# Query and key norm and rope in pairs of tiles, and one merged stage for routing and block tables

## The chip, the cores and the metric

One Trainium2 chip, all 8 of its cores. Each core has a tensor engine (TensorE, PE in the profile), VectorE (DVE), ScalarE (ACT), GpSimd (POOL) and SyncE (SP), which work through their own instruction queues in order and wait for one another on semaphores. All cores run the same program, each on two of the 16 sequences, with nothing exchanged between them. The metric is the device time of the slowest core, in microseconds, lower is better.

## The reference

One layer of an encoder for `x` of 16 x 2048 x 1024:

```python
h = rmsnorm(x, g_mix); proj = h @ w_in            # q k v | conv x B C | memory q | 3 gates
q_a = partial_rope(rmsnorm(q_a, g_qn), cos, sin)  # per head of 64, 12 heads, first 16 columns rotated
k_a = partial_rope(rmsnorm(k_a, g_kn), cos, sin)
# three groups of 4 heads: banded attention at dilation 1, 4, 16, combined by their denominators
# gated short convolution, cross attention into 256 memory rows, sigmoid merge, output projection
x = x + merged @ w_out
h2 = rmsnorm(x, g_ffn)
g_idx = top1(softmax(h2 @ w_rg + b_rg))           # 4 expert groups
e_idx = top2(softmax(expert logits of the group)) # 8 experts each
# weight = p_group * p_expert / sum; assignments sorted by expert, segments padded to blocks
x = x + moe(h2)                                   # down(silu(x@gate) * (x@up)) * weight, added per token
```

## The kernel before

Tokens lie in tiles of 128 on the partitions: 16 tiles per sequence (`NT`), 32 per core. A core handles sequence 0 and then sequence 1 in five stages with a barrier behind each (`barrier`, L370: every engine drains and waits for all five): row norm and transposes, attention, memory and convolution, merge, output projection with router logits. Then come routing, a last barrier, block tables, and the expert stage over 95 blocks of 128 gathered rows.

**Attention** runs three groups of heads one after the other (`bg` = 0 to 5 over both sequences). In each, 16 tiles of query and key are projected (8 matmuls into one PSUM bank each, `PF[n % 4]`), normed, roped and transposed into `qkT`. Only when all 16 are done do the v projections, scores and PV of the group start. The 16 tiles go through in 8 pairs `pr`:

- TensorE: for each pair the two projections (L386), then the transposes of the pair before (L405) into `PB[n % 2]`. A projection waits until the bank's tile of four before has been normed. The transposes wait for the rope (`s_qrot`) and for the copies that free `PB`.
- ScalarE: squares of both tiles (L735), root of both sums (L739), cast of both normed tiles to bf16 `qkb` (L745), then the copies of the pair before from `PB` to `qkT` (L723 and L725).
- VectorE: sums per head (L987), reciprocals (L990), products with the inverse root (L996), gain on the first 16 columns of each head (L1000), four rope products per tile (L1011), difference and sum into `qkb` (L1017, L1018).

**Routing** (one core's 32 tiles at once). VectorE makes group and expert one-hots `oh1`, `oh2` from the logits, their sum `Af` and its bf16 copy `Ab` (L1206). TensorE computes from `Ab` the ranks within each expert for both halves (L616, L619) and then the counts (L622). VectorE meanwhile computes the routing weights `wgt`, waits for all of it, and makes from one-hot and rank the row within the expert's segment and the expert number `eid` (L1218 to L1230). Behind the barrier, `block_tables` clears the six gather buffers `xg` (L1234), works out the blocks per expert (`nbe`, `incl`, `excl`), the expert of each block and from it the weight rows `widx` (L1255 to L1263), and then the row table: for each of 64 columns (tile and choice) a one-hot of the row within its block (L1274) and two of the block number, times token and times weight (L1275, L1277), four buffers deep. A TensorE matmul per column (L628) adds them up. From its result come `roww` and `rowi` (L1280 to L1285).

**Experts**: GpSimd loads weights by `widx` (first four at once), and with `rowi` gathers rows (L1439) and later adds results (L1447); TensorE waits for weights and rows.

Of the kernel before, what the change touches and what calls it, by code (L numbers as in the profile page):

```python
# [98 lines left out]
def build_nc():  # L99
# [80 lines left out]
    sqb = [ar.alloc("sqb%d" % i, [128, 512], F32) for i in range(2)]  # L180
    qkn = [ar.alloc("qkn%d" % i, [128, 8, 64], F32) for i in range(2)]
    qkb = [ar.alloc("qkb%d" % i, [128, 8, 64], BF16) for i in range(4)]
    rp = [ar.alloc("rp%d" % i, [128, 4, 8, 8], F32) for i in range(4)]
    s8 = [ar.alloc("s8%d" % i, [128, 8], F32) for i in range(2)]
# [49 lines left out]
    ar.off = loop_base  # L234
# [5 lines left out]
    tmp4 = ar.alloc("tmp4", [128, 2 * NT, 4, 8], F32)  # L240
# [8 lines left out]
    oh1 = ar.alloc("oh1", [128, 2 * NT, 32], F32)  # L249
    oh2 = ar.alloc("oh2", [128, 2 * NT, 32], F32)  # L250
    Af = ar.alloc("Af", [128, 2 * NT, 32], F32)
    Ab = ar.alloc("Ab", [128, 2 * NT, 32], BF16)
    posb = ar.alloc("posb", [128, 2 * NT, 32], F32)
    prod = ar.alloc("prod", [128, 2 * NT, 32], F32)
    rkf = ar.alloc("rkf", [128, 2 * NT, 2], F32)
    rki = ar.alloc("rki", [128, 2 * NT, 2], I32)
    rkj = ar.alloc("rkj", [128, 2 * NT, 2], I32)

# [10 lines left out]
    eid = ar.alloc("eid", [128, 32, 2], F32)  # L269
    rlo = ar.alloc("rlo", [128, 32, 2], F32)  # L270
    rhi = ar.alloc("rhi", [128, 32, 2], F32)
# [5 lines left out]

    ar = Arena(nc, XT_OFF + 2 * (NSLOT - 1) * WROW, XT_OFF + 2 * NSLOT * WROW)
    j128 = ar.alloc("j128", [128, 32], F32)
    le = ar.alloc("le", [128, 32, 32], F32)  # L280
# [3 lines left out]
    oh64 = ar.alloc("oh64", [128, 64, 32], F32)  # L284
    tb32 = oh64[:, 0:32, :]
    hi64 = ar.alloc("hi64", [128, 64], F32)
    isnew = ar.alloc("isnew", [128, NBLK], F32)
    wrow = ar.alloc("wrow", [128, NBLK], F32)
    ohlo = [ar.alloc("ohlo%d" % i, [128, 128], F32) for i in range(4)]
    rhv = [ar.alloc("rhv%d" % i, [128, 2, NBLK], F32) for i in range(4)]  # L290
    empty = ar.alloc("empty", [128, NBLK], F32)
    rowf = ar.alloc("rowf", [128, NBLK], F32)
    blkE = nc.alloc_sbuf_tensor_at("blkE", [128, NBLK, 32], F32, offset=XT_OFF + 2 * NSLOT * WROW + 24 * KB)
# [19 lines left out]
    s_qg, s_qkb, s_qrp = sem("qk_gained"), sem("qk_cast"), sem("qk_roped_parts")  # L313
# [31 lines left out]
    s_xz, s_hot, s_tab = sem("xg_zeroed"), sem("onehots_built"), sem("row_table_step")  # L345
# [29 lines left out]
    def tensor_program(e):  # L375
# [13 lines left out]
        def attention(b):  # L389
            for g in range(3):  # L390
# [6 lines left out]
                def qk_transposes(pr):  # L397
                    for i in (2 * pr, 2 * pr + 1):
                        n = bg * 16 + i
                        e.wait_ge(s_qrot, 2 * (n + 1))  # L400
                        if n >= 2:
                            e.wait_ge(s_qkT, 2 * (n - 1))
                        qf = qkb[n % 4][:].rearrange("p h d -> p (h d)")
# [6 lines left out]
                for pr in range(8):  # L410
                    for i in (2 * pr, 2 * pr + 1):
# [3 lines left out]
                        if n >= 4:  # L415
                            e.wait_ge(s_qkn, n - 3)
# [35 lines left out]
                e.wait_ge(s_qkn, 16 * (bg + 1))  # L452
# [160 lines left out]
        def routing():  # L613
            e.wait_ge(s_ab, 1)
            for h in range(2):
                e.matmul(PF[h][:], lhsT=utri[:], rhs=Ab[:, h * NT:(h + 1) * NT, :].rearrange("p t e -> p (t e)"), start=True, stop=False)  # L616
                for t in range(h * NT + NT - 1):
                    first = max(t + 1 - h * NT, 0)
                    e.matmul(PF[h][:, first * 32:512], lhsT=ones_b[:], rhs=Ab[:, t, :].unsqueeze(1).to_broadcast([128, NT - first, 32]),  # L619
                             start=False, stop=t == h * NT + NT - 2)  # L620
            for t in range(2 * NT):
                ins = e.matmul(PF[2][:, 0:32], lhsT=ones_b[:], rhs=Ab[:, t, :], start=t == 0, stop=t == 2 * NT - 1)  # L622
            ins.then_inc(s_rmm, 1)

        def row_table():
            for i in range(64):
                e.wait_ge(s_hot, i + 1)
                e.matmul(PF[0][:, 0:2 * NBLK], lhsT=ohlo[i % 4][:], rhs=rhv[i % 4][:].rearrange("p a b -> p (a b)"),  # L628
                         start=i == 0, stop=i == 63).then_inc(s_tab, 1)
# [69 lines left out]
        barrier(e, 2 + NSEQ * NSTAGE)  # L699
# [5 lines left out]
    def scalar_program(e):  # L705
# [9 lines left out]
        def attention(b):  # L715
            for g in range(3):
# [10 lines left out]

                for pr in range(8):
                    n0 = bg * 16 + 2 * pr
                    for p in range(2):  # L730
                        n = n0 + p
                        e.wait_ge(s_qmm, n + 1)
                        if n >= 2:
                            e.wait_ge(s_qss, n - 1)
                        e.activation(out=sqb[p][:], in_=PF[n % 4][:], func=AF.Square).then_inc(s_qsq, 1)  # L735
                    for p in range(2):
                        n = n0 + p
                        e.wait_ge(s_qss, n + 1)
                        e.activation(out=s8[p][:], in_=s8[p][:], func=AF.Sqrt, scale=1.0 / 64, bias=eps_c[:, 0:1]).then_inc(s_qrt, 1)  # L739
                    for p in range(2):  # L740
                        n = n0 + p
                        e.wait_ge(s_qg, n + 1)
                        if n >= 4:
                            e.wait_ge(s_qtr, n - 3)
# [893 lines left out]
```

## Time and profile before

| | us |
|---|---|
| time, median of 3 runs (lowest, highest) | 3013.59 (3012.09, 3017.66) |
| the profiled execution | 3018.16 |
| its span, slowest core (core 3) | 3016.4 |
| spans of all cores | 2970.7 to 3016.4 |
| TensorE busy (matmuls) | 2318.9, 77% |
| VectorE busy | 1354.7, 45% |
| ScalarE busy | 986.3, 33% |
| GpSimd busy | 684.8, 23% |

The profile is one execution, of which the slowest core is shown. Its own time, 3018.16, is 4.6 above the median of the timed runs, so a sum made against it is set off by that. Busy shares are means over stages with different limits: what an edit is worth has to be read within its stage.

### The profile page before, as it was taken

The page shows a single profiled execution, that of the slowest core. Times are in us where ns is not written, and L with a number is a line of the kernel's source. Part 1 is how long each engine was busy: PE and PEld are TensorE (multiplying, and loading weights), DVE is VectorE, ACT ScalarE, POOL GpSimd, SP SyncE. Part 2 cuts the span into 40 slices and gives each one's busy share as a digit, 9 for nine tenths or more (in the row PEclk, how much of TensorE's full clock was granted, in tenths as well). Part 3 has the DMA queues.
Part 4 walks back from the last instruction along what each step waited for, and adds up shares of the span by engine and source line. Part 5 has one row for each costly group of instructions (what it writes and reads, how often), then busy time and mean ns, then how long its engine had stood idle before and what let it go on. Part 6 is the DMA issues. An engine that isn't in the chain of part 4 may idle for free.

```text
span 3016.4 us, 41384 instructions; the slowest of 8 cores (2970.7 to 3016.4 us)
## 1 busy us (share of the span) xinstructions
PE 2318.9 (77%) x12564; PEld 1175.2 (39%) x12564; DVE 1354.7 (45%) x2828; ACT 986.3 (33%) x1929; POOL 684.8 (23%) x719
## 2 busy tenths in 40 slices
PE   2778788899987558777988999773766778667774
PEld 1345434344435424443433444452433334333332
DVE  5677645434434566664543444468421222122221
ACT  3656633422222346655343222230111122111211
POOL 0120000011000012001000100000355566555654
PEclk9788889999997778888999999886988889888887
DMA  6999748368537779986562581743688887988887
GB/s 160 108 112 120 102 66 98 49 85 116 71 55 195 173 140 117 111 107 98 76 87 44 92 116 20 162 153 123 206 201 209 201 208 130 240 194 201 163 196 123
DMA packets 117796, 394.35 MB, mean 131 GB/s; under 512 B 23622, under 2 KB 24646, under 8 KB 112848
## 3 DMA queue, kind: packets, MB, share of 16 engines
q0 software_dynamic: 93408, 328.82, 64.0%
q1 hardware_dynamic: 24176, 62.89, 6.8%
q8 instruction: 110, 1.80, 0.3%
q14 instruction: 102, 0.84, 0.1%
HBM read 659.26 MB, written 175.64 MB: 277 GB/s over the span
## 4 chain that ended last, share of the span: by engine, by line
PE 46%; DMA 23%; issue 11%; DVE 9%; ACT 6%; POOL 2%; POOLq 2%; DVEq 0%; ACTq 0%; SPq 0%
PE pf L386 32%; DMA out<-yt,rowi 17%; PE pb L386 7%; DMA wall<-wst,widx 2%; POOLq L371 2%; DMA xres<-x 2%; DVE s L987 2%; DMA xt<-x 1%; PE pf L628 1%; PE pf L447 1%; ACT qkT L723 1%; ACT qkT L725 1%; PE pf L468 1%; DVE ycv L1080 1%; PE pf L603 1%
## 5 line engine op out<-in xcount | busy, mean ns | idle before, releaser
L386 PE MATMUL pf<-wall,xgT 128*128 128x512 bf16 x1520 | 413.2, 421 | 227.7 <-DMA wall<-wst,widx 224.7
L1447 POOL DMA_INDIRECT out<-yt,rowi x190 | 303.9, 1599 | 311.8 <-DMA out<-yt,rowi 264.7
L386 PE MATMUL pf<-hT,wmg 128*128 128x512 bf16 x1536 | 346.3, 382 | 5.2 <-DVEq L371 5.2
L1299 DVE TENSOR_TENSOR actb<-pf,sa 128x512 bf16<-128x512 f32 x95 | 65.7, 692 | 575.0 <-PE pf L386 569.2
L386 PEld LDWEIGHTS pf<-wall,xgT 128*128 128x128 bf16 x1520 | 153.5, 106 | 428.3 <-issue 315.4
L860 ACT ACTIVATE sg<-pf 128x512 f32<-128x512 f32 x192 | 114.7, 597 | 413.3 <-PE pf L386 404.6
L386 PE MATMUL pf<-hT,wcv 128*128 128x512 bf16 x960 | 230.2, 394 | 3.2 <-DVE memT L951 2.2
L386 PEld LDWEIGHTS pf<-hT,wmg 128*128 128x128 bf16 x1536 | 151.2, 99 | 190.2 <-issue 11.9
L386 PE MATMUL pf<-wqkv,hT 128*128 128x512 bf16 x768 | 205.8, 431 | 19.9 <-POOLq L371 18.6
L894 ACT ACTIVATE sa<-pf 128x512 f32<-128x512 f32 x95 | 56.8, 598 | 458.4 <-PE pf L386 458.4
L386 PE MATMUL pf<-wall,actT 128*128 128x512 bf16 x760 | 179.5, 379 | 1.0 <-ACT actT L900 1.0
L1137 DVE TENSOR_TENSOR mtmp<-pf,sg 128x512 f32<-128x512 f32 x64 | 44.3, 692 | 265.1 <-PE pf L386 261.1
L1374 POOL DMA_DIRECT2D wcv<-w_cv x24 | 13.1, 559 | 624.6 <-PE pb L386 624.6
L1432 POOL DMA_INDIRECT wall<-wst,widx x95 | 100.3, 1056 | 218.9 <-DVE widx L1263 184.0
L1426 POOL DMA_DIRECT2D wst<-w_exp x192 | 100.1, 579 | 203.0 <-DVEq L371 203.0
L386 PEld LDWEIGHTS pf<-hT,wcv 128*128 128x128 bf16 x960 | 95.1, 101 | 117.4 <-issue 18.7
L386 PEld LDWEIGHTS pf<-wqkv,hT 128*128 128x128 bf16 x768 | 93.6, 125 | 114.2 <-issue 65.9
L906 ACT ACTIVATE yt<-pf,roww 128x512 f32<-128x512 f32 x95 | 65.4, 688 | 214.8 <-PE pf L386 176.8
L1378 POOL DMA_DIRECT2D wmg<-w_mg x48 | 26.0, 556 | 481.8 <-PE pf L386 359.9
L386 PE MATMUL pb<-wqkv,hT 128*128 128x256 bf16 (+1 forms) x848 | 128.1, 300 | 6.5 <-ACT qkT L725 6.5
L381 PE MATMUL pb<-ident,hb 128*128 128x128 bf16 x288 | 36.4, 306 | 121.7 <-DVE hb L947 121.7
L386 PE MATMUL pf<-wout,mT 128*128 128x512 bf16 x512 | 124.7, 401 | 5.4 <-DVEq L371 5.4
(232 smaller groups left out, 3846.0 us busy)
## 6 DMA issues: line engine op xcount, KB each, us to landing
wst<-w_exp POOLq DMA_DIRECT2D x192, 512.0 KB, 28.6
xt<-x SPq DMA_DIRECT2D x32, 512.0 KB, 5.2
xres<-x SPq DMA_DIRECT2D x32, 512.0 KB, 4.2
out<-x1t SPq DMA_DIRECT2D x64, 256.0 KB, 2.5
wmg<-w_mg POOLq DMA_DIRECT2D x32, 384.0 KB, 7.0
wqkv<-w_qkv POOLq DMA_DIRECT2D x18, 512.0 KB, 9.5
wcv<-w_cv POOLq DMA_DIRECT2D x24, 384.0 KB, 6.3
h2s<-h2b SPq DMA_DIRECT2D x32, 256.0 KB, 2.5
```

Of the source, the lines that this page charges most:

```text
L371: e.drain().then_inc(s_bar, 1)
L381: ins = e.transpose(out=PB[n % 2][:, k, :], in_=src[:, k * 128:(k + 1) * 128], identity=ident[:])
L386: ins = e.matmul(out, lhsT=lhs(k), rhs=rhs(k), start=k == 0, stop=k == nk - 1)
L860: e.activation(out=sg[j][:], in_=PF[j][:], func=AF.Sigmoid).then_inc(s_sg, 1)
L894: e.activation(out=sa[b % 2][:], in_=PF[0][:], func=AF.Silu).then_inc(s_sil, 1)
L906: e.activation(out=yt[b % NY][:, 0:512], in_=PF[2][:], func=AF.Copy, scale=roww[:, b:b + 1]).then_inc(s_yA, 1)
L987: e.tensor_reduce(out=s8[p][:], in_=sqb[p][:].rearrange("p (h d) -> p h d", h=8), axis=AX.X, op=ALU.add).then_inc(s_qss, 1)
L1137: e.tensor_tensor(out=mtmp[0][:], in0=PF[3][:], in1=sg[0][:], op=ALU.mult).then_inc(s_mg, 1)
L1299: e.tensor_tensor(out=actb[b % 2][:], in0=PF[1][:], in1=sa[b % 2][:], op=ALU.mult).then_inc(s_mul, 1)
L1426: e.dma_start(out=WST[ex * 128:(ex + 1) * 128, c], in_=W_EXP[ex, :, c]).then_inc(s_st, 16)
L1432: e.indirect_dma_start(out=wall[:, q * WROW:(q + 1) * WROW], out_offset=None, in_=WST, in_offset=bass.IndirectOffsetOnAxis(ap=widx[:, b:b ...
L1447: e.indirect_dma_start(out=OUT[h], out_offset=bass.IndirectOffsetOnAxis(ap=rowi[:, b:b + 1], axis=0), in_=yt[b % NY][:, h * 512:(h + 1) * ...
```

## The change

In attention the two tiles of a pair share instructions. `squares` and `sums` become functions that are called one pair ahead, on ScalarE and VectorE. The bf16 cast on ScalarE is gone: VectorE writes columns 16 to 64 of each head to `qkb` straight from PSUM and the first 16 to a small f32 tile `qr`, on which gain and rope work. Buffers: one `sqb` of two tiles, two `qkb` of two tiles, one `rp`. The TensorE program keeps its order.

```diff
@@ tensor_program, attention
                 def qk_transposes(pr):
-                    for i in (2 * pr, 2 * pr + 1):
-                        n = bg * 16 + i
-                        e.wait_ge(s_qrot, 2 * (n + 1))
+                    e.wait_ge(s_qrot, 2 * (bg * 8 + pr + 1))
+                    for p in range(2):
+                        n = bg * 16 + 2 * pr + p
+                        e.wait_ge(s_qkn, 2 * (n + 1))
...
@@ scalar_program, attention
+                def squares(pr):
+                    P = bg * 8 + pr
+                    for p in range(2):
+                        n = 2 * P + p
+                        e.wait_ge(s_qmm, n + 1)
+                        if P >= 1:
+                            e.wait_ge(s_qss, P)
+                        e.activation(out=sqb[:, p, :], in_=PF[n % 4][:], func=AF.Square).then_inc(s_qsq, 1)
+                    e.wait_ge(s_qss, P + 1)
+                    e.activation(out=s8[P % 2][:], in_=s8[P % 2][:], func=AF.Sqrt, scale=1.0 / 64, bias=eps_c[:, 0:1]).then_inc(s_qrt, 1)
+
+                squares(0)
                 for pr in range(8):
...
-                        e.activation(out=qkb[n % 4][:], in_=qkn[p][:], func=AF.Copy).then_inc(s_qkb, 1)
+                    if pr + 1 < 8:
+                        squares(pr + 1)
                     if pr >= 1:
                         qkT_write(pr - 1)
@@ vector_program, attention
+                def sums(pr):
+                    P = bg * 8 + pr
+                    e.wait_ge(s_qsq, 2 * P + 2)
...
+                    e.tensor_reduce(out=s8[P % 2][:], in_=sqb[:].rearrange("p t (h d) -> p (t h) d", h=8), axis=AX.X, op=ALU.add).then_inc(s_qss, 1)
+
+                sums(0)
                 for pr in range(8):
+                    P = bg * 8 + pr
+                    kb = qkb[P % 2]
+                    if pr + 1 < 8:
+                        sums(pr + 1)
+                    e.wait_ge(s_qrt, P + 1)
+                    e.reciprocal(out=s8[P % 2][:], in_=s8[P % 2][:]).then_inc(s_qrc, 1)
...
                     for p in range(2):
+                        bank = PF[(2 * P + p) % 4][:].rearrange("p (h d) -> p h d", h=8)
+                        rs = s8[P % 2][:, p * 8:(p + 1) * 8].unsqueeze(2)
+                        e.tensor_tensor(out=qr[:, p], in0=bank[:, :, 0:16], in1=rs.to_broadcast([128, 8, 16]), op=ALU.mult).then_inc(s_qkn, 1)
+                        e.tensor_tensor(out=kb[:, p, :, 16:64], in0=bank[:, :, 16:64], in1=rs.to_broadcast([128, 8, 48]), op=ALU.mult).then_inc(s_qkn, 1)
+                    e.wait_ge(s_qkn, 4 * P + 3)
+                    e.tensor_tensor(out=qr[:], in0=qr[:], in1=gqkB[:, :, 0:16].unsqueeze(1).to_broadcast([128, 2, 8, 16]), op=ALU.mult).then_inc(s_qg, 1)
...
+                    for q, (a, w) in enumerate(((t1, cB), (t2, sB), (t2, cB), (t1, sB))):
+                        e.tensor_tensor(out=rp[:, q], in0=a, in1=w, op=ALU.mult).then_inc(s_qrp, 1)
+                    e.wait_ge(s_qrp, 4 * P + 4)
+                    e.tensor_tensor(out=kb[:, :, :, 0:8], in0=rp[:, 0], in1=rp[:, 1], op=ALU.subtract).then_inc(s_qrot, 1)
+                    e.tensor_tensor(out=kb[:, :, :, 8:16], in0=rp[:, 2], in1=rp[:, 3], op=ALU.add).then_inc(s_qrot, 1)
```

In routing TensorE computes the counts first, under a semaphore of their own (`s_cnt`), and the ranks behind them, each half announced. VectorE writes `Ab` directly, works out `nbe`, `incl` and `excl` from the counts while the ranks are computed, adds the expert's first row `excl` to the ranks, and so needs no `eid`. The barrier is gone, the six memsets are GpSimd's (`zero_xg`, behind its staging). The weights `wgt` are computed behind `widx`. The row table's one-hots are built for eight columns in one instruction, two buffers deep, and TensorE gets them eight at a time.

```diff
@@ vector_program, routing
-            step(e.tensor_tensor(out=Af[:], in0=oh1[:], in1=oh2[:], op=ALU.add))
-            e.tensor_copy(out=Ab[:], in_=Af[:]).then_inc(s_ab, 1)
+            e.tensor_tensor(out=Ab[:], in0=oh1[:], in1=oh2[:], op=ALU.add).then_inc(s_ab, 1)
...
+            e.wait_ge(s_cnt, 1)
             step(e.tensor_copy(out=srun[:], in_=PF[2][:, 0:32]))
...
+                e.wait_ge(s_rmm, h + 1)
+                step(e.tensor_tensor(out=posb[:, h * NT:(h + 1) * NT, :], in0=PF[h][:].rearrange("p (t e) -> p t e", t=NT),
+                                     in1=along(excl[:], [128, NT, 32]), op=ALU.add))
@@ block_tables
-            for i in range(64):
...
+            for k in range(8):
+                rh = rhv[k % 2]
+                if k >= 2:
+                    e.wait_ge(s_tab, k - 1)
+                e.tensor_tensor(out=ohlo[k % 2][:], in0=along(io128[:], [128, 8, 128]),
+                                in1=over(rlo[:, k * 8:(k + 1) * 8], [128, 8, 128]), op=ALU.is_equal).then_inc(s_ohl, 1)
+                step(e.tensor_tensor(out=rh[:, :, 0, :], in0=along(blkno[:], bb), in1=over(hi64[:, k * 8:(k + 1) * 8], bb), op=ALU.is_equal))
+                step(e.tensor_tensor(out=rh[:, :, 1, :], in0=rh[:, :, 0, :], in1=over(wf[:, k * 8:(k + 1) * 8], bb), op=ALU.mult))
+                r4 = rh[:, :, 0, :].rearrange("p (t q) n -> p t q n", q=2)
+                e.tensor_tensor(out=r4, in0=r4, in1=tok1[:, k * 4:(k + 1) * 4].unsqueeze(2).unsqueeze(3).to_broadcast([128, 4, 2, NBLK]),
+                                op=ALU.mult).then_inc(s_hot, 1)
```

## Rows read from the trace of the kernel before

**Rows 1.** The page, its part on busy time: busy us, share, instructions.
```profile
PE 2318.9 (77%) x12564; PEld 1175.2 (39%) x12564; DVE 1354.7 (45%) x2828; ACT 986.3 (33%) x1929; POOL 684.8 (23%) x719
```
**Rows 2.** Timeline, one pair: start us, us, engine, line, tiles [idle before <-releaser].
```profile
104.16 1.10 ACT L735 ACTIVATE sqb<-pf 128x512 f32<-128x512 f32 x2
...
104.68 4.37 PE L386 MATMUL pf<-wqkv,hT 128*128 128x512 bf16 x16
...
104.88 1.28 DVE L987 TENSOR_REDUCE s<-sqb 128x8 f32<-128x512 f32 x2 [1.52 <-ACT sqb L735]
...
106.66 0.20 DVE L990 RECIPROCAL s<-s 128x8 f32<-128x8 f32 x1 [0.39 <-ACT s L739]
...
106.83 1.29 DVE L996 TENSOR_TENSOR qkn<-pf,s 128x512 f32<-128x512 f32 x2
...
108.03 0.49 DVE L1000 TENSOR_TENSOR qkn<-qkn,cst 128x128 f32<-128x128 f32 x2
...
108.43 0.22 DVE L1011 TENSOR_TENSOR rp<-qkn,cosT 128x64 f32<-128x64 f32 x1
108.46 1.15 ACT L745 ACTIVATE qkb<-qkn 128x512 bf16<-128x512 f32 x2 [1.91 <-DVE qkn L1000]
...
109.52 0.46 ACT L723 ACTIVATE qkT<-pb,cst 128x256 bf16<-128x256 bf16 x1
...
110.48 0.42 PE L405 MATMUL pb<-ident,qkb 128*128 128x128 bf16 x4 [1.43 <-ACT qkT L725]
...
110.94 1.10 ACT L735 ACTIVATE sqb<-pf 128x512 f32<-128x512 f32 x2
```
**Rows 3.** Timeline of routing and block tables, same columns.
```profile
2033.97 0.69 DVE L1206 CAST Ab<-Af 128x1024 bf16<-128x1024 f32 x1
...
2045.35 0.19 DVE L1218 COPY srun<-pf 128x32 f32<-128x32 f32 x1 [8.62 <-PE pf L622]
...
2059.74 0.91 DVE L1234 MEMSET xg<- 128x1024 bf16 x1 [0.51 <-DVEq L371]
...
2066.59 1.23 DVE L1247 TENSOR_TENSOR le<-io 128x1024 f32<-128x1024 f32 x1
...
2073.52 3.33 DVE L1255 TENSOR_TENSOR blkE<-blkno,incl 128x3040 f32<-128x3040 f32 x1
...
2082.30 0.21 DVE L1263 TENSOR_SCALAR widx<-wrow 128x95 int32<-128x95 f32 x1
...
2089.94 0.29 DVE L1274 TENSOR_SCALAR ohlo<-io,rlo 128x128 f32<-128x128 f32 x1
...
2090.85 42.92 PE L628 MATMUL pf<-rhv,ohlo 128*128 128x190 f32 x128 [45.61 <-DVE rhv L1277]
...
2135.75 0.21 DVE L1285 TENSOR_SCALAR rowi<-rowf 128x95 int32<-128x95 f32 x1
```
**Rows 4.** The chain that ended last, at a group's start: start us, us, what.
```profile
73.94 5.14 PE pf L386 x16
79.16 0.61 ACT sqb L735
```
**Rows 5.** Timeline of TensorE, start and end of the first group.
```profile
73.94 9.33 PE L386 MATMUL pf<-wqkv,hT 128*128 128x512 bf16 x32 [18.62 <-POOLq L371]
...
84.55 0.69 PE L405 MATMUL pb<-ident,qkb 128*128 128x128 bf16 x8 [1.28 <-DVE qkb L1017]
...
130.83 1.32 PE L405 MATMUL pb<-ident,qkb 128*128 128x128 bf16 x8 [5.57 <-ACT qkT L725]
...
133.23 1.88 PE L386 MATMUL pb<-wqkv,hT 128*64 128x256 bf16 x8 [1.08 <-ACT qkT L725]
```
**Rows 6.** Timeline of TensorE in the expert stage, behind pauses.
```profile
2279.38 3.57 PE L386 MATMUL pf<-wall,xgT 128*128 128x512 bf16 x8 [6.49 <-DMA wall<-wst,widx]
2283.17 2.95 PE L386 MATMUL pf<-wall,xgT 128*128 128x512 bf16 x8
...
2526.38 1.89 PE L386 MATMUL pf<-wall,xgT 128*128 128x512 bf16 x8 [0.92 <-DMA wall<-wst,widx]
...
2612.80 3.42 PE L386 MATMUL pf<-wall,xgT 128*128 128x512 bf16 x8 [3.29 <-DMA wall<-wst,widx]
```
**Rows 7.** Window behind a pause: us, busy by engine, clock, DMA share, GB/s.
```profile
2191.00:2192.00 1.00, 1.00 (x4) 0.29 (x2) 0.00 (x0) 0.00 (x0) 0.00 (x0) 0.50 0.12 23
```

More of the change, by code:

```diff
@@ L179, in build_nc @@
     den = ar.alloc("den", [64, SEQ // 2], F32)
[L180 to L184, printed above, removed]
+    sqb = ar.alloc("sqb", [128, 2, 512], F32)
+    qkb = [ar.alloc("qkb%d" % i, [128, 2, 8, 64], BF16) for i in range(2)]
+    qr = ar.alloc("qr", [128, 2, 8, 16], F32)
+    rp = ar.alloc("rp", [128, 4, 2, 8, 8], F32)
+    s8 = [ar.alloc("s8%d" % i, [128, 16], F32) for i in range(2)]
+    ar.off = R_OFF + 100 * KB
     PT = [ar.alloc("PT%d" % i, [128, 2, 256], BF16) for i in range(4)]
@@ L283, in build_nc @@
     excl = ar.alloc("excl", [128, 32], F32)
[L284 to L290, printed above, removed]
+    j128 = ar.alloc("j128", [128, 32], F32)
     empty = ar.alloc("empty", [128, NBLK], F32)
     rowf = ar.alloc("rowf", [128, NBLK], F32)
-    blkE = nc.alloc_sbuf_tensor_at("blkE", [128, NBLK, 32], F32, offset=XT_OFF + 2 * NSLOT * WROW + 24 * KB)
+    ar = Arena(nc, XT_OFF + 2 * (NSLOT - 1) * WROW, XT_OFF + 2 * NSLOT * WROW)
+    slot_at = ar.off
+    ohlo = [ar.alloc("ohlo%d" % i, [128, 8, 128], F32) for i in range(2)]
+    rhv = [ar.alloc("rhv%d" % i, [128, 8, 2, NBLK], F32) for i in range(2)]
+    ar = Arena(nc, slot_at + 8 * KB, slot_at + 16 * KB)
+    le = ar.alloc("le", [128, 32, 32], F32)
+    tb32 = ar.alloc("tb32", [128, 32, 32], F32)
     sem = nc.alloc_semaphore
@@ L614, in routing @@
             e.wait_ge(s_ab, 1)
+            for t in range(2 * NT):
+                ins = e.matmul(PF[2][:, 0:32], lhsT=ones_b[:], rhs=Ab[:, t, :], start=t == 0, stop=t == 2 * NT - 1)
+            ins.then_inc(s_cnt, 1)
             for h in range(2):
@@ L618, in routing @@
                     first = max(t + 1 - h * NT, 0)
[L619 to L623, printed above, removed]
-        def row_table():
-            for i in range(64):
-                e.wait_ge(s_hot, i + 1)
-                e.matmul(PF[0][:, 0:2 * NBLK], lhsT=ohlo[i % 4][:], rhs=rhv[i % 4][:].rearrange("p a b -> p (a b)"),
-                         start=i == 0, stop=i == 63).then_inc(s_tab, 1)
+                    ins = e.matmul(PF[h][:, first * 32:512], lhsT=ones_b[:], rhs=Ab[:, t, :].unsqueeze(1).to_broadcast([128, NT - first, 32]),
+                                   start=False, stop=t == h * NT + NT - 2)
+                ins.then_inc(s_rmm, 1)
+        def row_table():
+            for k in range(8):
+                e.wait_ge(s_ohl, k + 1)
+                e.wait_ge(s_hot, k + 1)
+                for i in range(8):
+                    ins = e.matmul(PF[3][:, 0:2 * NBLK], lhsT=ohlo[k % 2][:, i, :], rhs=rhv[k % 2][:, i].rearrange("p a b -> p (a b)"),
+                                   start=k == 0 and i == 0, stop=k == 7 and i == 7)
+                ins.then_inc(s_tab, 1)
         def experts():
@@ L1232, in block_tables, with along @@
+        def along(v, shape):
+            return v.unsqueeze(1).to_broadcast(shape)
         def block_tables():
-            for i in range(NX):
-                e.memset(xg[i][:], 0.0).then_inc(s_xz, 1)
-            step(e.tensor_scalar(out=j128[:], in0=io128[:, 0:32], scalar1=128.0, scalar2=None, op0=ALU.mult))
-            io_e = io128[:, 0:32]
             step(e.tensor_copy(out=blkno[:].rearrange("p (i s) -> p i s", s=NSLOT),
                                in_=io128[:, 0:NBLK].rearrange("p (s i) -> p i s", s=NSLOT)))
-            def over(v, shape):
-                return v.unsqueeze(2).to_broadcast(shape)
@@ L1469, in experts, with zero_xg @@
                 e.wait_ge(s_add[h], 16 * NBLK)
+        def zero_xg():
+            for i in range(NX):
+                e.memset(xg[i][:], 0.0).then_inc(s_xz, 1)
         staged = [0]
```

184 lines of the change are left out of this document (66 added, 118 removed).

## The prediction

> **What bounds the kernel now.** I read the page first: TensorE is busy for 77% of the span of the slowest core, VectorE for 45%, and all cores run the same program, so one core's stages can be priced one by one [rows 1]. The change touches two stages, and I looked at each through the timeline, asking at every wait what ended last.
>
> *Query and key stage* (6 groups of 8 pairs of token tiles). In the middle of a group a pair takes 6.78 us: the squares of one pair start at 104.16 and those of the next at 110.94 [rows 2]. The reader should follow the chain through that period: squares on ScalarE, two sums on VectorE, root and reciprocal, two norm products (106.83), gain (108.03), the cast on ScalarE (108.46), then four transposed copies from 109.52, and only then the next squares. TensorE is not in that loop. Its 16 projection matmuls (104.68 to 109.05) run beside it, and it waits only 1.43 us for the copies [rows 2]. The loop is VectorE and ScalarE taking turns, with TensorE one pair ahead.
>
> *Routing.* After the last logits nothing else runs. VectorE computes one-hots, waits 8.62 us for the prefix matmuls, makes the tables and then 192 small one-hot instructions, and the expert stage waits for `rowi` at 2135.75 [rows 3]. This stretch is serial, so whatever is cut from it is cut from the end, as long as the next wait (the first gathered rows, which need `rowi`) stays the last. The weights need `widx`, which comes much earlier (2082.30).
>
> **Part 1: the pairs.** Read per engine the edit is a saving: one sum for two, one root, one gain, four rope products for eight, and no cast on ScalarE. What decides is the order. In the new VectorE program the sums of pair p+1 stand before the norm of pair p. They need the squares of p+1, and so both projections of p+1. In the TensorE program, unchanged, the transposes of pair p stand behind the projections of p+1 and before those of p+2. Taken together: projections p+1, squares, sums p+1, norm to rope of p, transposes of p, projections p+2. Every link waits for the one before it, on in-order engines. TensorE's lead of one pair is gone, and the period is the sum and no longer the longest of two loops. Today the rope of p needs no projection of p+1.
>
> The links, from the end of the second projection:
> - to the second square 0.08 (at the start of a group 16 matmuls end at 79.08 and the square starts at 79.16 [rows 4]), square to sums 0.72 [rows 2].
> - One sum over 1024 columns. Two over 512 take 1.28 together, the next instruction can be issued after about 1.15. Reciprocal 0.20, and 0.10 until a dependent instruction starts. This lag is (6.93 - 6.34)/6: six dependent instructions, five of 1.23 and one of 0.19, take from 2066.59 to 2073.52 [rows 3].
> - Norms, now four reads of PSUM per pair. Gains of 128 columns are issued 0.20 apart (108.03 to 108.43 for two), norms of 512 columns 0.60 apart (106.83 to 108.03) [rows 2], so 128 columns cost 0.20 and 384 cost 0.47: 2 x 0.67 = 1.34.
> - Gain over 256 columns 0.42 + 0.10 (the line through 128 columns in 0.28 and 1024 in 1.23 [rows 3]), four rope products of 128 columns 3 x 0.20 + 0.28 + 0.10, two sums 0.20 + 0.28: 1.98.
>
> Sum 0.80 + 1.15 + 0.30 + 1.34 + 1.98 = 5.57, with the hand over to TensorE 5.65 us. Nothing of TensorE lies beside it. Bounds: 5.2 if no dependent start costs anything, 6.2 if every PSUM read costs its whole duration.
>
> The norm instructions are where a rule of the Trainium skill speaks against the change: VectorE: DVE Perf Modes, section on the TRN2 errata, gives a VectorE read of PSUM a fixed part of 120 cycles against 58 for SBUF. Estimated by that page, splitting each norm in two would cost 1.57 us a pair in place of 1.34, some 10 us over the kernel. The rows show 0.60 between two 512-column reads of PSUM, less than the page's 0.66, and I go by them.
>
> Then TensorE's own part, and here its clock decides. TensorE will sit idle for about 5.7 us in every period. The trace shows what such a pause does: each of the six groups now ends with a pause of 5.5 to 5.7 us, and its 8 transposes then take 1.32 us where they take 0.69 at the start, with 8 half-width matmuls in 1.88 behind them [rows 5]. In the expert stage the 28 longest pauses, of 3.29 to 10.99 us, are all followed by 8 matmuls in 3.2 to 3.6 us, against 1.89 behind short ones [rows 6], with a granted clock of 0.50 just behind one [rows 7]: 1.2 GHz of 2.4. The low clock then lasted for 3.0 to 6 us of work (at the long end 8 matmuls in 3.57, four transposes, and 2.95 for the next 8 [rows 6]). I take 4.2, about the middle of the eleven that I followed. Transposes and projections of a pair are 7.7 us of work at the low clock (16 matmuls x 0.427, 3.57 less its tail over 8, and 8 transposes at a quarter of that), so 4.2 + (7.7 - 4.2)/2 + 0.2 for the tail = 6.15. **Period: 5.65 + 0.06 + 6.15 = 11.86 us, in place of 6.78.**
>
> A group. From the end of its first 32 matmuls to the first v matmul it now takes 49.96 us (83.27 to 133.23 [rows 5]), 51.0 and 51.7 in the next two groups: mean 50.9. The new one: 5.65 to the rope of pair 0, six periods 71.2, the rope of pair 7 straight behind that of pair 6 (3.6, it has no sums ahead of it), transposes and four copies as now 2.4: 82.8. Difference 31.9, times 6 groups **+191 us**. No other work fills this: the expert staging on GpSimd's queue runs beside it and ends before the group stage does, and the drain ahead of the memory stage starts from the last v matmul, so it moves with it.
>
> **Part 2: routing**, from the end of `Ab` on:
> - cast of `Af` gone (0.69 + 0.10 [rows 3]); counts ahead of the prefix sums delay these by about 1.9 us (32 matmuls at the low clock); the two adds into `posb` end about 0.9 earlier than the copies now.
> - expert numbers (`eid`): four instructions of 1.33 gone, -5.3.
> - barrier, six memsets of 0.91 and `j128`: -6.8. The memsets now stand on GpSimd's queue behind the staging and ahead of the weight loads, done some 35 us before `widx`. If the staging were late, they would cost 5.5 again.
> - `le` to `excl`, 2066.59 to 2073.52: -6.9, hidden behind the prefix matmuls, where VectorE now idles 8.62. Without that cover they would cost it again.
> - the 64 x 32 one-hot and its sum, from `widx` to 2089.94: -7.5.
> - the weight chain (seven small instructions), today in the prefix wait, now stands after `widx`: +2.2.
> - the loop. Today 43.9 us from the first one-hot to the end of the row table's matmuls (2090.85 + 42.92) and the read behind it. By the line above 8 x 95 columns cost 0.94. A round of eight tiles is 1.15 + 1.05 + 1.05 + 0.87 = 4.12, eight rounds 33.0. Then TensorE works off the last eight tiles, 2.7 to 5.3 (a pair of its two-pass matmuls keeps the pace of 0.67 now, even at the low clock at the start): 36.1 in all, -7.8. At worst TensorE stays at the low clock at 5.3 a round: 46.7, +3.
>
> Sum -0.9 - 5.3 - 6.8 - 6.9 - 7.5 + 2.2 - 7.8 = **-33 us** (from -22 to -36). `rowi` then comes 40 us behind `widx` (53 today), still behind the four weight loads, so the expert stage starts 33 us earlier relative to routing.
>
> **Rivals.**
> - *The clock holds.* Same serial chain, but TensorE stays at 2.4 GHz: transposes 0.55, projections 3.62 (twice the 8 in 1.89 of [rows 6], less one tail): period 9.88, group 70.7, +119, in all 3100 us; with the 0.273 us a matmul of [rows 2] 3127. For it: pauses of 2.2 us leave the clock alone today. Against it: the 28 pauses above, and the six at the groups' ends.
> - *The clock never comes back* within a pair: 13.57 a period, +253, 3233 us. Against it: it came back in all pauses followed.
> - *The other side: the pairs overlap after all and the saving shows.* If the norm of p were released before the projections of p+1 end, the period would be the longest engine's own work, about 4.9 us (VectorE 1.15 + 0.3 + 1.34 + 1.98; TensorE 4.37 + 0.55): -1.9 x 42 steady pairs = -78, with routing 2903 us. It decides at one place, the wait of the new sums for both squares of the next pair. The program's order speaks against it.
> - *The routing edit does nothing*: the expert stage is set by its weights, not by `rowi`: 3205 us. For it: weights wait for `widx` and 12 MB must land. Against it: they are issued right behind `widx` and take some 30 us of 40.
>
> **How the numbers follow.** The profiled execution took 3018.2 us (span 3016.4), 4.6 above the median of the runs. 3018.2 + 191 - 33 = 3176, less 4.6: **3172 us**. Its own range is 3147 to 3197: the chain's bounds are -0.45 and +0.55 over 42 links, the clock's return some 10 us either way, routing 5. Chances: forecast 0.74, clock holds 0.12, never comes back 0.04, overlap 0.04, routing nothing 0.06. The range for 8 in 10 runs from 3115 (the slower half of the clock rival) to 3210. A measurement of this kernel can tell about 0.2%, 6 us; faster 0.04, same 0.01, slower 0.95.
>
> **What would show it.** In the profile after, TensorE's transposes of pairs wait some 5.7 us for VectorE's rope in every period; squares of successive pairs start about 11.9 us apart; the granted clock falls to 0.50 once in every period, and VectorE is busy for under half of it (0.7 now). The group takes 91 us from its first matmul to the first v matmul. If VectorE starts a norm while TensorE projects the next pair, the chain is wrong. In routing, `rowi` comes some 69 us behind `Ab` (101 now), and VectorE's idle ahead of the counts is under 1 us.

## The result and the profile after

The changed kernel is **slower: 1.0613 times the time before, 95% interval 1.0585 to 1.0641**, against runs of the kernel before on the same chip with a median of 3012.84 us; that is some 3198 us, 185 more. The forecast was 3172 (3115 to 3210). In most executions of the changed kernel one die ran at a lower clock than the other and longer, so that their plain median is 3371 us; the ratios and medians given here and below leave such executions out, and where only one is left it stands as a time without a ratio. The profiled execution took 3199.06 us.

Four stretches of each core, in us, the median of the 8 cores (the differences between kernels are the point here):

| stretch | before | after | forecast change | measured |
|---|---|---|---|---|
| first square to last query/key transposes (2 sequences, 6 groups) | 1262.2 | 1484.3 | +191 | +222 |
| from there to the routing's first maximum | 679.6 | 678.6 | 0 | -1 |
| routing, to `rowi` | 113.0 | 80.5 | -33 | -32.5 |
| experts | 865.8 | 869.3 | 0 | +3.5 |

The first stretch is more than attention: it also holds the later stages of sequence 0 and the row norm of sequence 1. From the first projection of each group to its first v matmul the six groups took 355.2 us before and 577.5 after (sums over the trace, median of the cores), so the 222 us are all in the query and key part.

On the page of the changed kernel (busy us, share and count; then groups with their mean ns and the idle time ahead of them), TensorE lost share and the pair's transposes wait for the last rope instruction for 286 us in all:

```profile
PE 2350.8 (74%) x12564; PEld 1198.0 (37%) x12564; DVE 1305.8 (41%) x2318; ACT 922.6 (29%) x1785; POOL 690.4 (22%) x725
...
L408 PE MATMUL pb<-ident,qkb 128*128 128x128 bf16 x384 | 48.6, 307 | 286.1 <-DVE qkb L1025 286.1
L388 PE MATMUL pf<-wqkv,hT 128*128 128x512 bf16 x768 | 243.4, 489 | 20.4 <-POOLq L373 18.9
...
L990 DVE TENSOR_REDUCE s<-sqb 128x16 f32<-128x1024 f32 x48 | 58.6, 1220 | 328.4 <-ACT sqb L741 328.4
```

VectorE does what the change says: it is busy for 1305.8 us, 49 less than before [rows 1]. Its 48 paired sums wait 328 us for squares.

One pair in the timeline of core 2, the slowest (start us, us, engine, line, tiles, idle before and its releaser), to be laid beside [rows 2]. Rows below are of core 2 too unless another is named.

```profile
106.23 0.60 ACT L741 ACTIVATE sqb<-pf 128x512 f32<-128x512 f32 x1 [6.08 <-PE pf L388]
107.95 0.60 ACT L741 ACTIVATE sqb<-pf 128x512 f32<-128x512 f32 x1 [1.13 <-PE pf L388]
108.72 1.22 DVE L990 TENSOR_REDUCE s<-sqb 128x16 f32<-128x1024 f32 x1 [6.68 <-ACT sqb L741]
109.86 0.24 DVE L999 RECIPROCAL s<-s 128x16 f32<-128x16 f32 x1
...
110.34 0.29 DVE L1008 TENSOR_TENSOR qr<-pf,s 128x128 f32<-128x128 f32 x1 [0.24 <-DVE s L999]
...
111.67 0.41 DVE L1011 TENSOR_TENSOR qr<-qr,cst 128x256 f32<-128x256 f32 x1
112.26 0.29 DVE L1022 TENSOR_TENSOR rp<-qr,cosT 128x128 f32<-128x128 f32 x1 [0.17 <-DVE qr L1011]
...
113.47 0.28 DVE L1025 TENSOR_TENSOR qkb<-rp 128x128 bf16<-128x128 f32 x1
114.11 1.01 PE L408 MATMUL pb<-ident,qkb 128*128 128x128 bf16 x8 [6.31 <-DVE qkb L1025]
```

It is one chain. The squares wait for projections, the sums wait for squares, the norm stands behind the sums of the next pair, and TensorE's transposes wait 6.31 us for rope. Between the second square and the transposes nothing runs beside it except ScalarE's root and copies.

TensorE alone in the first group, beside [rows 5]:

```profile
74.04 8.95 PE L388 MATMUL pf<-wqkv,hT 128*128 128x512 bf16 x32 [18.90 <-POOLq L373]
89.36 1.01 PE L408 MATMUL pb<-ident,qkb 128*128 128x128 bf16 x8 [6.37 <-DVE qkb L1025]
90.16 5.98 PE L388 MATMUL pf<-wqkv,hT 128*128 128x512 bf16 x16
...
164.40 1.01 PE L408 MATMUL pb<-ident,qkb 128*128 128x128 bf16 x8 [6.35 <-DVE qkb L1025]
168.19 1.01 PE L408 MATMUL pb<-ident,qkb 128*128 128x128 bf16 x8 [2.78 <-DVE qkb L1025]
170.58 1.89 PE L388 MATMUL pb<-wqkv,hT 128*64 128x256 bf16 x8 [1.38 <-ACT qkT L731]
```

From 89.36 to 164.40 there are six periods: **12.51 us each** (12.59 over the groups of all cores), against 6.78 before and 11.86 forecast. The group takes 96.5 us from its first matmul to the first v matmul (170.58 - 74.04; forecast 91).

Windows of 1 us across one pair (busy by engine, granted clock, DMA share, GB/s):

```profile
115.00:116.00 1.00, 1.00 (x5) 0.37 (x3) 0.00 (x0) 0.00 (x0) 0.00 (x0) 0.50 0.94 107
...
118.00:119.00 1.00, 1.00 (x4) 0.34 (x3) 0.00 (x0) 0.31 (x1) 0.00 (x0) 0.58 0.89 90
119.00:120.00 1.00, 1.00 (x6) 0.49 (x5) 0.00 (x0) 0.29 (x1) 0.00 (x0) 1.00 1.04 123
```

The clock is at 0.50 (1.2 GHz) from the pause up to about 118.8 and at 1.00 (2.4 GHz) behind it: 4.7 us of work at the low level, once in each period.

Routing, beside [rows 3]:

```profile
2254.64 1.23 DVE L1212 TENSOR_TENSOR Ab<-oh,oh 128x1024 bf16<-128x1024 f32 x1
...
2257.45 0.19 DVE L1218 COPY srun<-pf 128x32 f32<-128x32 f32 x1 [0.17 <-DVE le L1215]
...
2273.35 3.33 DVE L1249 TENSOR_TENSOR blkE<-blkno,incl 128x3040 f32<-128x3040 f32 x1
...
2282.14 0.21 DVE L1257 TENSOR_SCALAR widx<-wrow 128x95 int32<-128x95 f32 x1
...
2284.51 1.23 DVE L1274 TENSOR_TENSOR ohlo<-io,rlo 128x1024 f32<-128x1024 f32 x1
...
2293.87 1.23 DVE L1274 TENSOR_TENSOR ohlo<-io,rlo 128x1024 f32<-128x1024 f32 x1 [1.06 <-PE pf L634]
...
2321.68 0.26 DVE L1283 TENSOR_SCALAR empty<-pf 128x95 f32<-128x95 f32 x1 [3.08 <-PE pf L634]
...
2323.55 0.21 DVE L1288 TENSOR_SCALAR rowi<-rowf 128x95 int32<-128x95 f32 x1
```

From the end of `Ab` (2255.87) to the end of `rowi` (2323.76) are 67.9 us, 101.3 before. The wait of 8.62 us ahead of `srun` is 0.17 now, the loop takes 4.10 us a round, and one round waited 1.06 us for TensorE.

### The profile page after: what moved, and what is told of

The parts are those of the page before. It is cut to its first block, busy times and chain, and to the rows that moved or that the text cites. A ratio compares the mean times of both kernels' runs of the same rounds, so it can differ in the third digit from the quotient of the medians.

```text
span 3197.3 us, 40152 instructions; the slowest of 8 cores (3164.3 to 3197.3 us)
## 1 busy us (share of the span) xinstructions
PE 2350.8 (74%) x12564; PEld 1198.0 (37%) x12564; DVE 1305.8 (41%) x2318; ACT 922.6 (29%) x1785; POOL 690.4 (22%) x725
## 4 chain that ended last, share of the span: by engine, by line
PE 48%; DMA 21%; DVE 11%; issue 11%; ACT 3%; POOL 2%; POOLq 2%; DVEq 1%; ACTq 0%; SPq 0%
PE pf L388 36%; DMA out<-yt,rowi 16%; PE pb L388 6%; POOLq L373 2%; DMA wall<-wst,widx 2%; DMA xres<-x 2%; DVE rp L1022 1%; PE pb L408 1%; DMA xt<-x 1%; PE pf L450 1%; POOL out L1449 1%; PE pf L471 1%; ACT sqb L741 1%; DVE ycv L1087 1%; DVE qkb L1009 1%
## 5 line engine op out<-in xcount | busy, mean ns | idle before, releaser
L388 PEld LDWEIGHTS pf<-wall,xgT 128*128 128x128 bf16 x1520 | 153.9, 106 | 420.8 <-issue 308.9
L408 PE MATMUL pb<-ident,qkb 128*128 128x128 bf16 x384 | 48.6, 307 | 286.1 <-DVE qkb L1025 286.1
L388 PE MATMUL pf<-wqkv,hT 128*128 128x512 bf16 x768 | 243.4, 489 | 20.4 <-POOLq L373 18.9
L990 DVE TENSOR_REDUCE s<-sqb 128x16 f32<-128x1024 f32 x48 | 58.6, 1220 | 328.4 <-ACT sqb L741 328.4
L741 ACT ACTIVATE sqb<-pf 128x512 f32<-128x512 f32 x96 | 56.8, 596 | 358.6 <-PE pf L388 358.6
L388 PEld LDWEIGHTS pf<-wqkv,hT 128*128 128x128 bf16 x768 | 103.0, 137 | 145.7 <-issue 111.7
L408 PEld LDWEIGHTS pb<-ident,qkb 128*128 128x128 bf16 x384 | 37.2, 138 | 306.2 <-issue 306.2
```

The lines of the kernel that those rows point to most:

```text
L388: ins = e.matmul(out, lhsT=lhs(k), rhs=rhs(k), start=k == 0, stop=k == nk - 1)
L741: e.activation(out=sqb[:, p, :], in_=PF[n % 4][:], func=AF.Square).then_inc(s_qsq, 1)
L990: e.tensor_reduce(out=s8[P % 2][:], in_=sqb[:].rearrange("p t (h d) -> p (t h) d", h=8), axis=AX.X, op=ALU.add).then_inc(s_qss, 1)
```

## Experiments

The changed kernel has two parts, and the forecast rests on them being independent; so each was run alone. Below, "attention" is the first stretch of the table above, the median of the cores, with all that it holds.

**Routing alone** (the attention code of the kernel before, the routing code of the changed one).

```diff
-        def attention(b): ...   # of the changed kernel, three engines, with its tiles
+        def attention(b): ...   # of the kernel before
```

> The kernel before with the new routing and block tables alone, its attention as before. The theory that the routing gain arrives whole, since rowi is what the expert stage waits for: 33 us less, 2980 us, rowi some 68 us behind Ab. The rival that the weights or something else sets the start of the experts: within 0.2% of 3013.

Measured: 0.9899 of the kernel before, 95% 0.9835 to 0.9963, that is 31 us less (the medians are 2989.10 and 3022.15). Routing took 80.7 us against 113.0 and the attention 1262.4 against 1262.2. The routing edit gives its 32 us and nothing of it is taken back later.

**Attention alone** (the other half).

```diff
-        def attention(b): ...   # of the kernel before, three engines, with its tiles
+        def attention(b): ...   # of the changed kernel
```

> The kernel before with the new attention alone, its routing as before. If the two parts are independent, this takes what the changed kernel takes plus the 33 us of routing, 3231 us, with a pause of 6.3 us ahead of the transposes of every pair. If part of the loss comes from an interaction of the two, it is clearly less.

Measured: 3263.66 us, one execution and so no ratio, 33 above the 3231 expected. One core made that time; the other seven took 3201 to 3234, and why that one took longer is open. In the trace cores 0 to 3 can be used. There the attention took 1481 to 1493 us and routing 113: what the changed kernel shows in its attention plus what the kernel before shows in its routing. The whole loss is in the attention.

**The order undone, the pairing kept.** Two serial causes could hide in the attention: the pairing itself (one norm for two tiles) or the order (sums of the next pair first). This kernel is the changed one with every pair's sums directly ahead of its own norm, and ScalarE's root and copies ahead of the next squares:

```diff
-                sums(0)
                 for pr in range(8):
...
-                    if pr + 1 < 8:
-                        sums(pr + 1)
+                    sums(pr)
...
                 squares(0)
                 for pr in range(8):
-                    if pr + 1 < 8:
-                        squares(pr + 1)
+                    root(pr)
                     if pr >= 1:
                         qkT_write(pr - 1)
+                    if pr + 1 < 8:
+                        squares(pr + 1)
```

> The changed kernel with the order alone undone: VectorE sums a pair just ahead of its own norm, ScalarE takes root, copies of the pair before, then the squares of the next pair. Pairing, split norms and routing stay. The theory that the order costs all (sums of the next pair ahead of the norm make one chain through TensorE): TensorE projects the next pair under the norm and rope again, a pair takes 5.6 to 6.3 us, the group 52 to 56, in all 2930 to 2965 us. The rival that the paired or split instructions and their waits cost: a pair stays above the 6.78 of before and the kernel above 2985.

Measured: **0.981 of the kernel before**, 95% 0.9753 to 0.9866; attention 1243.0 us against 1484.3. Rows of its timeline on core 5:

```profile
96.27 0.62 PE L408 MATMUL pb<-ident,qkb 128*128 128x128 bf16 x8 [2.63 <-DVE qkb L1027]
96.72 5.30 PE L388 MATMUL pf<-wqkv,hT 128*128 128x512 bf16 x16
101.98 0.61 PE L408 MATMUL pb<-ident,qkb 128*128 128x128 bf16 x8
...
108.95 0.61 PE L408 MATMUL pb<-ident,qkb 128*128 128x128 bf16 x8 [2.90 <-DVE qkb L1027]
```

The pause of 6.3 us is gone; what is left comes on this core at every second pair, up to 2.9 us, and transposes take 0.61 in place of 1.01. So the order cost 241 us of attention time, and the pairing under the old order gains 19. The gain over routing alone is 27 us in the time (0.0089 of 3022), where the two intervals overlap, and 19 in the stage.

**Which half of the order.** The same undoing on ScalarE alone, and on VectorE alone.

> ScalarE's half of the order undone alone: root of a pair, copies of the pair before, then the next squares; VectorE as in the changed kernel (sums of the next pair ahead of norm). Main theory: nothing changes, period 12.5 us a pair and about 3199, since the squares of p+1 wait for projections that end later than the copies. Rival, that ScalarE's half carries it: the period falls towards 6.3 and the time towards 2970.

Measured: 3200.28 us, one execution, attention 1482.2. Nothing changed, as the main theory said. The transposes wait as before:

```profile
99.45 1.01 PE L408 MATMUL pb<-ident,qkb 128*128 128x128 bf16 x8 [6.24 <-DVE qkb L1029]
...
111.25 1.01 PE L408 MATMUL pb<-ident,qkb 128*128 128x128 bf16 x8 [6.31 <-DVE qkb L1029]
```

> VectorE's half of the order undone alone: sums of a pair right ahead of its own norm; ScalarE as in the changed kernel (next squares and root, then the copies of the pair before). Main theory, that VectorE's sums of the next pair ahead of norm make the chain serial: this alone gives back most, since the projections of pair p+2 no longer wait for anything of p+1 on VectorE. What is left is ScalarE: root(p+1), which waits for the sums behind rope(p), stands ahead of the copies of p-1, for which the transposes of p wait: sums 1.1, root 0.5, copies 1.5, transposes 0.8, projections 3.6, last square 0.8 are 8.3 us a pair at the full clock, up to 10.5 with low-clock work; against 12.5: 42 x (2.0 to 4.2) = 84 to 176 us less than 3199, about 3060. Rival, that ScalarE's half carries it: the period stays near 12.5 and the time near 3199.

Measured: 1.0232 of the kernel before, 95% 1.012 to 1.0343 (3083.53 median), attention 1370.7: 114 us given back, inside the 84 to 176 of the main theory. The rest is where it was said to be, in ScalarE's copies behind the root:

```profile
101.92 0.38 PE L408 MATMUL pb<-ident,qkb 128*128 128x128 bf16 x4 [3.41 <-ACT qkT L731]
...
111.58 0.38 PE L408 MATMUL pb<-ident,qkb 128*128 128x128 bf16 x4 [3.41 <-ACT qkT L731]
...
119.56 0.38 PE L408 MATMUL pb<-ident,qkb 128*128 128x128 bf16 x4 [3.41 <-ACT qkT L731]
```

Periods of 9.66 and 7.98 us, and the releaser is now ScalarE's copy and not rope. VectorE's hoisted sums are the cause that must go first; with them gone ScalarE's order becomes the next wait, worth another 128 us. ScalarE's order alone is worth nothing. In this run four cores also lost some 30 us between the two sequences, outside the edit; the six groups alone took 451.4 us, so by them the two parts are 126 and 115 of the 241.

**The clock held.** The forecast put part of the loss down to the low clock behind each pause. This kernel is the changed one with 22 matmuls of 512 columns (`NFILL`), whose results nobody reads, in every pause:

```diff
+                e.wait_ge(s_oev, 16 * bg)
                 for pr in range(8):
...
                     if pr >= 1:
+                        for f in range(NFILL):
+                            e.matmul(PF[4][:], lhsT=ident[:], rhs=hT[:, 0, 0:512], start=True, stop=True)
                         qk_transposes(pr - 1)
```

> The changed kernel with 22 idle matmuls of 512 columns (into a bank that is free in this stage, result unused) ahead of the transposes of each pair, so that TensorE works through its pause. The chain of waits stays. The theory that the low clock behind each pause is a term of its own, 2 us a pair: a pair falls from 12.5 to about 10.4 us, in all 60 to 85 us less than the changed kernel, some 3120. If the clock is not what makes the projections long, no gain, or a loss of up to 30 us by the added matmuls.

Measured: 1.0386 of the kernel before, 95% 1.0317 to 1.0455 (1.0613 for the changed kernel), 68 us less for extra work. TensorE:

```profile
100.58 0.61 PE L409 MATMUL pb<-ident,qkb 128*128 128x128 bf16 x8 [1.50 <-DVE qkb L1029]
101.03 3.62 PE L389 MATMUL pf<-wqkv,hT 128*128 128x512 bf16 x16
104.49 4.91 PE L425 MATMUL pf<-hT,ident 128*128 128x512 bf16 x22
110.97 0.61 PE L409 MATMUL pb<-ident,qkb 128*128 128x128 bf16 x8 [1.58 <-DVE qkb L1029]
```

The granted clock is 1.00 across such a period, the transposes take 0.61 and the projections 3.62, and the period is 10.39, as expected. From first matmul to first v matmul this group takes 83.9 us against 96.5. So of the 12.51 us, 2.1 are the low clock, and the chain stays: 6.32 us from the end of the projections (104.65) to the transposes (110.97).

**Waits put ahead.** The measured pause is 6.3 us, the forecast had 5.7. The rows show where: 0.48 from reciprocal to norm (0.30 forecast), 0.59 from gain to rope (0.52), 0.64 from the last rope half to the transposes (0.42). At each of these places the program waits for the late semaphore first and then for one or two that were met long ago. This kernel puts those first, the old rope's wait too, and drops TensorE's second wait for the norm by asking for both tiles in one:

```diff
                 def qk_transposes(pr):
-                    e.wait_ge(s_qrot, 2 * (bg * 8 + pr + 1))
                     for p in range(2):
...
+                        if p == 0:
+                            e.wait_ge(s_qrot, 2 * (bg * 8 + pr + 1))
...
+                    if P >= 1:
+                        e.wait_ge(s_qrp, 4 * P)
+                        e.wait_ge(s_qrot, 2 * P)
+                    if P >= 2:
+                        e.wait_ge(s_qtr, 2 * (P - 1))
                     e.wait_ge(s_qrt, P + 1)
                     e.reciprocal(out=s8[P % 2][:], in_=s8[P % 2][:]).then_inc(s_qrc, 1)
                     e.wait_ge(s_qrc, P + 1)
-                    if P >= 1:
-                        e.wait_ge(s_qrp, 4 * P)
-                    if P >= 2:
-                        e.wait_ge(s_qtr, 2 * (P - 1))
```

> The changed kernel with its waits in another order: the one that is released last now stands last, ahead of the instruction (transposes: gain copies and norm first, rope last; norm: the old rope parts and transposes first, then root and reciprocal; rope: the old rope ahead of the gain). Theory A, that the serial chain is longer than forecast because already met waits stand between the late one and the instruction: the idle time from reciprocal to norm falls from 0.24 to about 0.1 us, and transposes start 0.15 us instead of 0.36 behind the end of the second rope half; a pair's period falls from 12.68 to about 12.3 and the time by 42 x 0.35 = 15 us, to about 3183. Theory B, that these lags are the hand-over itself: every gap and the period stay as they were, about 3198. Gain to rope (0.17) should move under A and not under B.

Measured: 3166.47 us, one execution, 33 less than the changed kernel's 3199.06 where 15 was expected; attention 1459.9, 24 less on the median core. Its pair:

```profile
108.78 0.24 DVE L1006 RECIPROCAL s<-s 128x16 f32<-128x16 f32 x1
...
109.13 0.29 DVE L1011 TENSOR_TENSOR qr<-pf,s 128x128 f32<-128x128 f32 x1
...
110.46 0.41 DVE L1014 TENSOR_TENSOR qr<-qr,cst 128x256 f32<-128x256 f32 x1
...
110.98 0.29 DVE L1023 TENSOR_TENSOR rp<-qr,cosT 128x128 f32<-128x128 f32 x1
...
112.19 0.28 DVE L1026 TENSOR_TENSOR qkb<-rp 128x128 bf16<-128x128 f32 x1
...
112.62 1.01 PE L410 MATMUL pb<-ident,qkb 128*128 128x128 bf16 x8 [5.90 <-DVE qkb L1026]
```

From start to start 0.35, 0.52 and 0.43: 0.13, 0.07 and 0.21 us less, 0.41 in the pause (6.31 to 5.90). The first group's six periods now average 11.89. Theory A holds: a wait that is already met costs 0.07 to 0.11 us when it stands between the late one and its instruction. The trace of the changed kernel records the waits themselves, which the rows leave out: ahead of the norm three stand at 110.14, 110.21 and 110.28, 0.07 us apart, and ahead of TensorE's transposes three at 113.80, 113.91 and 114.01, 0.11 apart. The period fell by 0.62; the other 0.2 are projections that take 5.19 in the mean of these six periods against 5.37. That part was not expected, and why they do stays open.

**Transposes one pair later.** In the kernel with the order undone, the pairs of core 5 come 5.6 to 5.7 and 6.7 to 7.0 us apart in turn, since projections stand behind transposes that wait 2.6 to 2.9 us for rope. TensorE now takes them a pair later:

```diff
-                    if pr >= 1:
-                        qk_transposes(pr - 1)
+                    if pr >= 2:
+                        qk_transposes(pr - 2)
+                qk_transposes(6)
                 qk_transposes(7)
```

> The changed kernel with sums in place as in e3, and TensorE's transposes of a pair behind the projections of the pair after next instead of the next; ScalarE takes the next squares ahead of the copies. In e3 the pairs come 5.56 and 7.12 us apart in turn: the long ones are those where the projections stood behind transposes that waited 2.6 to 2.9 us for rope. If that wait is the whole loss, VectorE alone sets the pace, 5.56 us a pair, 0.78 less than e3's mean of 6.34: 42 x 0.78 = 33 us less than e3's 2966, about 2933, ratio 0.970. Rival: the same pause stands elsewhere (projections waiting for norm to free their banks) or the clock falls in it, then the time is that of e3, ratio 0.981.

Measured: **0.9757 of the kernel before**, 95% 0.9718 to 0.9795 (2943.06 median), attention 1227.4. Its TensorE:

```profile
99.87 3.61 PE L388 MATMUL pf<-wqkv,hT 128*128 128x512 bf16 x16 [1.49 <-DVE qkb L1012]
103.32 0.61 PE L408 MATMUL pb<-ident,qkb 128*128 128x128 bf16 x8
105.41 3.61 PE L388 MATMUL pf<-wqkv,hT 128*128 128x512 bf16 x16 [1.49 <-DVE qkb L1012]
```

Every pair takes 5.54 us at full clock, VectorE sets the pace, and TensorE's projections wait 1.49 us for its norm. VectorE has one wait of 0.50 us left in each pair, for ScalarE's root:

```profile
102.30 1.21 DVE L995 TENSOR_REDUCE s<-sqb 128x16 f32<-128x1024 f32 x1
104.02 0.25 DVE L1002 RECIPROCAL s<-s 128x16 f32<-128x16 f32 x1 [0.50 <-ACT s L747]
```

From sums to reciprocal are 1.72 us here and 1.14 in the changed kernel. Those 0.58 us are what the early sums hide in VectorE's pair, and they are paid for with the ring.

The pace is as expected (5.56), the gain is not: 16 us in the stage for 33. The mean of e3, 6.34 in the expectation, was taken from two pairs. Over the groups of all cores six of its seven intervals average 5.98 us, and the seventh is 5.54 already, which leaves 36 x 0.44 = 16.

> e6 with the waits in the order of e5. Theory A (met waits cost time): VectorE's pair falls from 5.56 to about 5.3 us and the time by about 10 us against e6, to about 2923. Theory B: no difference from e6.

Measured: 0.9752, 95% 0.9707 to 0.9797 (2941.69 median), attention 1224.5. VectorE's pair fell from 5.54 to 5.34 us, as Theory A says (0.13 and 0.07), and 42 x 0.2 = 8 us should come of it. The six groups alone took 308.9 us against 321.5, 13 less, but the stretch between the two sequences, which the edit does not touch, was 9 us longer (777.3 against 768.5), so the stage shows 3. Why it was longer is open. In the time the two cannot be told apart.

## Why the prediction was right, and where it was off

**The serial chain: right.** The forecast named the place, sums of p+1 ahead of the norm of p, and the order projections, squares, sums, norm to rope, transposes. The timeline shows that order link by link, and taking the hoist away from VectorE alone breaks it (1.0613 to 1.0232). The rival in which the pairs overlap is excluded as long as the hoist stands; undoing it is what makes the saving show. Its size there (4.9 us a pair) was not reached: 5.54, and 5.34 with the waits ahead. With the sums in place the wait for ScalarE's root, 0.50 us a pair, is no longer hidden.

**Its length: too short, the one term that missed beyond its error.** Forecast 5.65 us plus 0.06, measured 6.31. Link by link: projections' end to the second square 0.15 (0.08 forecast), square to sums 0.77 (0.72), sums to reciprocal 1.14 (1.15), reciprocal to norm 0.48 (0.30), the four norms 1.33 (1.34), gain to rope 0.59 (0.52), rope 1.21 to the last half (1.18), from there to the transposes 0.64 (0.42). The step that failed was the one that took the lag of a dependent instruction from six instructions with one wait each and used it where two or three waits stand. It is outside the stated bounds, 5.2 to 6.2, since those varied the dependent start down and the PSUM reads up, and not the dependent start up. There are 42 such pauses, and 0.6 each makes 25 of the 31 us by which the attention was underestimated. With the waits put ahead the three links are 0.35, 0.52 and 0.43. That the period is then 11.89, beside 11.86 forecast, is in part luck: the pause is still 5.90 for 5.71, and TensorE's own part 5.99 for 6.15.

**The norms at 1.34: right.** They were issued from 110.34 to 111.67. The Trainium skill, VectorE: DVE Perf Modes, in its section on the TRN2 errata, has a fixed 120 cycles for a read of PSUM, by which they would take an estimated 1.57; this trace, with 1.33, doesn't agree for reads that follow one another.

**The low clock: right.** It was forecast to return once in each period, with 6.15 us for transposes and projections. Between the pauses are 12.51 - 6.37 = 6.1 us. "Never comes back" would have made a period of 13.57. The measured length at 0.50 was 4.7 us in the pair shown, against 4.2 taken; the pairs differ, projections taking 4.6 in some and 5.5 to 6.0 in others behind pauses of 6.25 to 6.47. That the low clock was at work and not only present is shown by the run that held it: 10.39 us a pair, where the rival "the clock holds" gave 9.88; the difference of 0.51 is mostly the chain again.

One thing that the forecast held for that rival, that pauses of 2.2 us leave the clock alone in the kernel before, is not so. On core 3 its trace has, in the first group of sequence 1:

```profile
1131.16 0.38 PE L405 MATMUL pb<-ident,qkb 128*128 128x128 bf16 x4 [2.22 <-ACT qkT L725]
1131.89 0.58 PE L405 MATMUL pb<-ident,qkb 128*128 128x128 bf16 x4 [0.35 <-ACT qkT L725]
1132.27 4.98 PE L386 MATMUL pf<-wqkv,hT 128*128 128x512 bf16 x16
```

The granted clock was 0.80 over the microsecond from 1131 and 0.50 from 1132 to 1135, and the 16 projections took 4.98 us against 3.62 at the full clock. Nothing in the forecast sum hung on it, but the rival deserved less than its 0.12.

**Routing, -33: right,** at -32.5 in the stage and -31 in the time with that part alone. `rowi` stands 67.9 us behind `Ab` (69 forecast), the rounds take 4.10 (4.12), VectorE idles 0.17 ahead of the counts. From the first one-hot to the read behind the last matmuls are 37.2 us (36.1); the 1.1 is one round that waited for TensorE. The memsets on GpSimd's queue started at 2244.74 and took 5.40, and the first weight load stands at 2283.23, 33 us behind their end (some 35 forecast). The rival that routing does nothing is refuted.

**The sum.** +222.1 - 32.5 + 3.5 - 1 makes +192 for the medians over cores, and the ratio 185. The measured 3198 is 26 above the forecast 3172, at the upper edge of the range of the likeliest case (3147 to 3197). The 42 pauses of 0.6 us too much are 25 of that. That they look like nearly all of it is in part luck: by stages the forecast is 34 short (31 in attention, 3 in the rest), and 7 of these do not show in the time of the slowest core. In the profiled executions the median core took 190 us longer and the slowest 181, since the cores of the kernel before lay further apart. The other terms came out.

## What to carry to other kernels

Doing a step for two tiles at once and starting its first half an iteration early are two edits, to be priced apart: together with the routing edit, the pairing cost 185 us with the early start, won 57 without it, and 73 with the consumer moved an iteration later. Before an instruction is hoisted on an in-order engine, write down for each engine what of iteration p now stands behind an input of p+1; if that closes a ring through all engines, the period becomes the sum of their parts, plus what the clock loses in the pauses. In such a ring every wait counts, so the one that comes last belongs last.

## What was not expected of the hardware

- A wait that is already met costs 0.07 us on VectorE and about 0.10 on TensorE if it stands between the late wait and the instruction (0.59 to 0.52 with one moved, 0.48 to 0.35 with two, 0.64 to 0.43 with two on TensorE). The rows show this only as idle time of the engine, put down to the late releaser; the trace has the waits as records of 0.02 us on VectorE and 0.05 on TensorE, one every 0.07 and 0.11 us. The Trainium skill, Perfetto Trace Analysis, section on per-engine timelines, says of an instruction that only the sequencer handles that the time in its semaphore wait lies outside what the profiler reports, and that the sequencer fetches the next one only behind its execution and semaphore update. The trace agrees: the gap is longer than the records in it, and it grows with the number of waits.
- Extra matmuls that nobody reads made the kernel faster: 22 in each pause, 68 us less in all, with the granted clock at 1.00 across the period.
- The length of the low clock varies behind equal pauses: projections took 4.60, 5.56, 5.96, 4.55 and 5.54 us behind pauses of 6.25, 6.31, 6.47, 6.31 and 6.32.
